# Up weights split once and kept in DRAM, in a chunked transformer block on one core

**Profile.** One profiled execution on the slowest core, in us unless ns is written; L12 is line 12 of the kernel. 1 busy time (PEld: TensorE's weight loads), 2 busy tenths in 40 slices (PEclk: granted clock), 3 DMA queues, 4 the chain that ended last, 5 costly groups with the idle time before them and its releaser, 6 DMA issues.

```text
span 2631.7 us, 32289 instructions
## 1 busy us (share of the span) xinstructions
PE 2615.2 (99%) x11772; PEld 2147.5 (82%) x11772; DVE 1606.7 (61%) x2211; ACT 808.6 (31%) x1405; POOL 1540.9 (59%) x1860
## 2 busy tenths in 40 slices
PE   9999999999999999999999999999999999999999
PEld 6888888888888888788888788888888888888887
DVE  8985879677967796767556601168745455401276
ACT  2542452444344533433232220023322222310021
POOL 6767223213321220589889853388988888743586
PEclk9999999999999999999999999999999999999999
DMA  7868787878787976354556674447444545754535
GB/s 279 312 248 323 272 321 260 291 256 317 263 288 253 320 268 237 134 173 160 184 176 219 216 296 159 152 144 276 150 149 144 169 147 170 262 194 145 172 133 176
DMA packets 275550, 579.60 MB, mean 220 GB/s; under 512 B 22976, under 2 KB 113344, under 8 KB 274752
## 3 DMA queue, kind: packets, MB, share of 16 engines
q1 hardware_dynamic: 244144, 493.64, 54.7%
q10 hardware_dynamic: 31248, 83.90, 8.3%
HBM read 422.25 MB, written 155.19 MB: 219 GB/s over the span
## 4 chain that ended last, share of the span: by engine, by line
PE 91%; DMA 3%; POOL 3%; DVE 2%; issue 1%; SPq 0%; ACT 0%; ACTq 0%; DVEq 0%
PE ps L1284 10%; PE ps L1507 10%; PE ps L1501 10%; PE ps L1503 10%; PE ps L1280 9%; PE ps L1281 9%; PE ps L1270 7%; PE ps L1272 7%; PE ps L1271 7%; PE ps L1338 2%; PE ps L1339 2%; PE ps L1342 2%; POOL w_lo L729 2%; DMA w_stage<-in_weights 2%; PE ps L1323 1%; PE ps L1320 1%
## 5 line engine op out<-in xcount | busy, mean ns | idle before, releaser
L729 POOL TENSOR_TENSOR w_lo<-w_stage,w_hi 128x256 fp32r<-128x256 f32 x1184 | 1016.9, 889 | 25.6
L725 POOL CAST w_hi<-w_stage 128x1024 fp32r<-128x1024 f32 (+2 forms) x320 | 350.6, 1096 | 532.0 <-DMA w_stage<-in_weights 346.1
L1501 PE MATMUL ps<-comb_hi,w_hi 128*128 128x512 f32 x1232 | 479.5, 389 | 1.7 <-DVE comb_lo L2045 1.4
L1503 PE MATMUL ps<-comb_lo,w_hi 128*128 128x512 f32 x1232 | 479.3, 389 | 0.0
L739 POOL TENSOR_TENSOR up_quad<-up_quad 128x128 f32<-128x128 f32 x88 | 43.9, 498 | 499.7 <-DMA up_quad<-in_up_quads 499.7
L1507 PE MATMUL ps<-comb_hi,w_lo 128*128 128x512 f32 x1232 | 330.3, 390 | 2.6 <-POOL w_lo L729 2.5
L1840 DVE SCALAR_TENSOR_TENSOR ps<-conv_in,col,ps 128x512 f32<-128x512 f32 x436 | 294.1, 747 | 0.8
L1507 PEld LDWEIGHTS ps<-comb_hi,w_lo 128*128 128x128 f32 x1232 | 230.6, 188 | 53.5 <-POOL w_lo L729 6.0
L1280 PE MATMUL ps<-ring_hi,w_hi 128*128 128x512 f32 x704 | 273.9, 389 | 0.0
L1281 PE MATMUL ps<-ring_lo,w_hi 128*128 128x512 f32 x704 | 273.9, 389 | 0.0
L1501 PEld LDWEIGHTS ps<-comb_hi,w_hi 128*128 128x128 f32 x1232 | 231.3, 188 | 50.6 <-DVE comb_lo L2045 1.9
(11 more groups left out here) (257 smaller groups left out, 4601.4 us busy)
## 6 DMA issues: line engine op xcount, KB each, us to landing
w_hi<-split_weights SPq DMA_DIRECT2D x138, 512.0 KB, 3.8
w_lo<-split_weights SPq DMA_DIRECT2D x138, 512.0 KB, 5.0
w_stage<-up_sums SPq DMA_DIRECT2D x176, 256.0 KB, 3.2
w_stage<-in_weights SPq DMA_DIRECT2D x86, 512.0 KB, 4.8
w_stage<-in_up_raw SPq DMA_DIRECT2D x132, 256.0 KB, 3.0
w_stage<-in_weights SPq DMA_DIRECT2D x64, 384.0 KB, 3.4
split_weights<-w_hi SPq DMA_DIRECT2D x46, 512.0 KB, 2.8
split_weights<-w_lo SPq DMA_DIRECT2D x46, 512.0 KB, 4.2
```

What stands on the lines that cost most here:

```text
L725: nc.gpsimd.tensor_copy(w_hi[:, slot, 0:many], w_stage[:, slot, 0:many]).then_inc(w_hi_ready, 1)
L729: last = nc.gpsimd.tensor_tensor(w_lo[:, slot, k:end], w_stage[:, slot, k:end], w_hi[:, slot, k:end].bitcast(F32), ALU.subtract)
L1501: nc.tensor.matmul(ps[:, bank], w_hi[:, slot, first + k], comb_hi[i][:, k], start=start and k == 0, stop=False, skip_group_check=True)
L1503: nc.tensor.matmul(ps[:, bank], w_hi[:, slot, first + k], comb_lo[i][:, k], start=False, stop=False, skip_group_check=True)
```

**Starting point.**

| what | value |
|---|---|
| profiled execution, its own time | 2633.52 us |
| its span | 2631.7 us |
| TensorE busy | 2615.2 us (99%), 11772 matmuls |
| GpSimd busy | 1540.9 us (59%) |
| granted TensorE clock | 1.00 in all stretches asked for |
| DMA | 579.60 MB, mean 220 GB/s |
| HBM | 422.25 MB read, 155.19 MB written |
| up phase of the first couple | from 1085 us, past 1499 us |
| up phase of the second couple | from before 1880 us to 2277 us |

**Task.**

```python
u = rms_norm(h, g_pre_ffn[i])
gate, val = jnp.split(u @ w_up[i], 2, axis=-1)      # w_up: 1024 x 5632
gate = causal_depthwise_conv(gate, ffn_dw_w[i], ffn_dw_b[i])
f = (jax.nn.gelu(gate, approximate=True) * val) @ w_down[i]
h = h + rms_norm(f, g_post_ffn[i])
```

**Modification.** The up blocks of the first couple are stored in both parts after their split, as the mixer's blocks of chunk 0 are. The second couple loads the two parts (512 KB each) rather than the 512 KB of raw tiles and sums, and GpSimd doesn't split them; TensorE waits there for the loads. `split_weights` grows from 54 blocks to 131. Nothing else in the order of loads or products differs.

```diff
-    _split = _b >= B_WP or _c == 0
-    _kept = _b < B_WP and _c == 0
+    _split = _b >= B_WP and not (_b >= B_UP and _c) or _c == 0
+    _kept = (_b < B_WP or _b >= B_UP) and _c == 0
...
+def kept_at(b):
+
+    return b if b < B_WP else B_WP + b - B_UP
...
-                if b >= B_UP:
+                if b >= B_UP and SPLIT[n]:
                     load_quad(2 * (b - B_UP), slot, 0)
                     load_quad(2 * (b - B_UP) + 1, slot, 1)
                 elif SPLIT[n]:
...
                 else:
                     sp.dma_start(w_hi[:, slot].bitcast(F32).rearrange("p k n -> p (k n)"),
-                                 split_weights[b, 0]).then_inc(w_loaded[slot], 16)
+                                 split_weights[kept_at(b), 0]).then_inc(w_loaded[slot], 16)
                     sp.dma_start(w_lo[:, slot].bitcast(F32).rearrange("p k n -> p (k n)"),
-                                 split_weights[b, 1]).then_inc(w_loaded[slot], 16)
+                                 split_weights[kept_at(b), 1]).then_inc(w_loaded[slot], 16)
...
-                sp.dma_start(split_weights[b, 0],
+                sp.dma_start(split_weights[kept_at(b), 0],
                              w_hi[:, slot].bitcast(F32).rearrange("p k n -> p (k n)")).then_inc(w_stored[slot], 16)
-                sp.dma_start(split_weights[b, 1],
+                sp.dma_start(split_weights[kept_at(b), 1],
                              w_lo[:, slot].bitcast(F32).rearrange("p k n -> p (k n)")).then_inc(w_stored[slot], 16)
...
-                rounded_there(a, b)
+                if a:
+                    ready(a, b)
+                else:
+                    rounded_there(a, b)
...
-    split_weights = nc.dram_tensor("split_weights", (B_WP, 2, P, 8 * P), F32, kind="Internal").ap()
+    split_weights = nc.dram_tensor("split_weights", (B_WP + UPS, 2, P, 8 * P), F32, kind="Internal").ap()
```

**Predicted.** The prediction took TensorE as the bound where the change acts, with 0 us gained in the second up phase; for the first up phase's stores it added 56 us to 2634 us, forecasting 2690 us, range 2648 to 2740 us.

**Outcome.** New time over old: 1.0317, so slower.

The change takes the kernel from 2633.95 to 2717.94 us (2715.04 to 2720.85, two runs); the ratio is 1.0317, with a 95% interval of 1.0292 to 1.0342. It is slower, and the time lies inside the range of the prediction.

What follows compares the result with a forecast made beforehand.

Steps and rivals of the forecast that it cites:

- the gain in the second up phase: Second up phase: about 170 us of GpSimd splitting per half goes, off the path as TensorE is the bound; gain 0 us.
- the reads there: Second up phase: 512 KB more read a block, some 97 GB/s on top of 154 to 164, should cost nothing.
- The step: First up phase: stores add 0.52 to DMA shares of 0.47 and 0.60, giving 0.99 and 1.12; 25 to 72 us more.
- The loop of store, load and split: First up phase: load queues behind a store, only then can GpSimd split; some 0.7 us a block, 77 times, 54 us.
- the two sums of the throughput: First up phase's two halves: 25 us more at a full DMA share, some 72 us more at nine tenths of it.
- The way to the other side: First up phase: three slots hide the stores as in chunk 0; only 3 us of idle time is won, giving 2631 us.

**Why the prediction was right on the range and half wrong on the cause.**

**The main cause.** The change costs 84 us because in the first up phase a load of weights no longer goes out when TensorE frees a slot. In SyncE's program it stands directly behind 1 MB of stores of an earlier block, which wait for GpSimd's split; then it lands in 5.0 to 5.1 us rather than 3.0 to 3.3, and the next split starts late. In the chain of waits this round trip took 6.1 us a block over five blocks, where TensorE needs 5.4. With one more slot for blocks 40 to 73 alone, and the store issued one block later there, all the bytes kept, those blocks went from 6.8 to 5.8 us and the kernel from 2717.94 to 2679.74 us.

**That the gain in the second up phase is 0 us was right.** TensorE made 884 matmuls in 200 us there before and after, though GpSimd's 172.65 us of work had gone. With the second couple put back to splitting, and the stores kept, the kernel took 2719.38 us.

**That the reads there cost nothing was right.** They raised the traffic to 249 GB/s at a share of 0.68, and TensorE was busy 200.00 of 200 us.

**That the phase takes 25 to 72 us more because the DMA engines are near their full share was wrong as a cause.** The step reckoned that the stores fill the DMA engines (0.99 and 1.12 of their time) and that their throughput sets the time. After the change the share was 0.85 to 0.89. Stores of the same size (75 instead of 77) that waited for nothing and held no slot, issued ahead of SyncE's wait for the slot, gave 2649.17 us against 2633.74, 15 us, while the phase moved 334 and 358 GB/s. With the load issued ahead of the store the share was lower still, 0.75 to 0.79, and the kernel slower, 2753.03 us. The rate of 367 GB/s at a full share, taken from chunk 0, was sound: with the fourth slot the core moved 370 GB/s at a share of 1.01. What failed was to take a demand near the full share for the limit.

**The loop of store, load and split, some 0.7 us more for a block, 77 times, or 54 us, had half of the mechanism and was mis-sized.** It had the load queue behind the store and the split wait for the load. It did not have that SyncE holds the load back until an earlier block is split (196.2 us of waits from 1100 to 1550 us), and no row gave its 0.7 us: it lies between the two sums of the throughput, whose cause was wrong. So it is partly luck that 56 us was forecast where 84 came, and that the time lies inside the range. Measured: 254 / 961 x 24 = 6.34 us a block over the first 40 blocks, where before it was 254 / 1111 x 24 = 5.49, and 6.84 us over the later 35, where before it was 160 / 691 x 24 = 5.56; 40 x 0.85 + 35 x 1.28 = 79 us, against the 81 us by which the end of the phase moved. The phase's other traffic grows there, which may be why the later blocks lose more: without the change it moved 162 GB/s in the first stretch and 201 in the second. No run separates that.

**The way to the other side, that the slots hide the stores as they do in chunk 0, did not come.** Chunk 0 runs the same order, and TensorE is busy 252.64 of 255 us in it. But there 42 blocks took 240 us, 5.7 us each, as TensorE has attention to do between them, and the split took 4.2 us a block rather than 4.7. In the up phase a block is followed by a block, and 5.4 us is all there is. Which of the two decides was not tested.

**The parts don't add.** The order and the waits with an eighth of the bytes cost 26 us (2660.61); there the loads went out late and landed in 3.3 to 3.4 us. The bytes without waits, issued before the slot is free, cost 15 us (2649.17); there the loads went out in time and landed in 4.3 to 5.4 us. Together that is 41 of 84. Each alone leaves the round trip near TensorE's pace; a late load that also lands late leaves it above. The same free stores issued directly ahead of each load, after the slot is free, show it without any wait for a split: 2709.76 us, 76 us more than without them. There the loads landed in 5.2 to 6.0 us, and to issue one took SyncE 1.2 us rather than 0.4, as it took 1.15 in the change.

The Trainium skill, "DMA: Bandwidth & Descriptors", section "Queues, rings and completion order", says that a DMA engine takes descriptors in the order of the ring, and that the increment of a semaphore lands only after every earlier write of that engine. By that rule a load behind 1 MB of stores is told landed only after them; the trace agrees: in none of the 58 blocks loaded between 1100 and 1480 us were both loads told landed ahead of a store that was issued before them, and the loads took 5.0 to 5.1 us against 3.0 to 3.3. No run separates the part of this order from the plain sharing of the engines.

**What stays open.** TensorE's clock fell in the waits. The granted clock of the 20 us stretches from 1080 to 1620 us fell below 1.00 in 12 of 27; it was 1.00 there before the change in all of 22 stretches up to 1520 us. The clock follows the waits and isn't their cause: from 1160 to 1180 us TensorE made 70 matmuls rather than 90 at a clock of 1.00. From 1085 to 1512 us before the change TensorE was busy 423.44 us, with 1858 matmuls; from 1085 to 1593 us after it 453.55 us, with 1860. So of the 81 us TensorE spent 51 idle and 30 on matmuls that took longer. That doesn't make 30 us the price of the clock: TensorE has only 16 of the 500 us of the chain that ended last there, so faster matmuls should for the most part only have waited longer. No run held the clock. The 46 us that the fourth slot didn't give back lie in large part in the 40 blocks that it didn't serve, which still took 254 / 975 x 24 = 6.25 us, 40 x 0.76 = 30 us; in the blocks that it served, 5.8 us is still above the 5.56 of before, at a DMA share of 1.01. The slot and the later store were not tried apart.

**What to carry to other kernels.**

Work taken off an engine that doesn't end a wait was worth nothing here, and what pays for it must be looked at in the phase that pays. For a rotation of few buffers, add up the round trip (issue, landing, conversion, store, in the order of the program that issues them) and divide it by the blocks that it spans; if that is above what the bound engine takes for a block, the traffic is too slow, as here at a DMA share of 0.85 to 0.89, before the DMA engines are full. Before putting a store into the queue and order that the next load uses, ask what the load will now stand behind.

**What the runs showed of the hardware that was not expected.**

After one wait of 3.1 us TensorE's clock stood at half. In the kernel after, the granted clock in windows of 4 us:

```profile
core 0: us, PE busy (x), PEclk, DMA share, GB/s
...
1516.00:1520.00 4.00, 4.00 (x18) 1.00 1.08 394
1520.00:1524.00 4.00, 0.94 (x3) 0.78 0.95 341
1524.00:1528.00 4.00, 2.89 (x7) 0.50 0.03 8
1528.00:1532.00 4.00, 3.82 (x9) 0.50 0.77 263
1532.00:1536.00 4.00, 4.00 (x18) 0.94 1.03 375
```

and the matmuls on both sides of the wait in the timeline (start, us, line, idle time before and its releaser):

```profile
1518.98 1.07 PE L1515 MATMUL ps<-comb_hi,w_lo 128*128 128x512 f32 x4
1523.11 0.79 PE L1509 MATMUL ps<-comb_hi,w_hi 128*128 128x512 f32 x1 [3.06 <-POOL w_hi L730]
1523.70 0.63 PE L1511 MATMUL ps<-comb_lo,w_hi 128*128 128x512 f32 x1
1524.13 0.63 PE L1509 MATMUL ps<-comb_hi,w_hi 128*128 128x512 f32 x1
```

After 3.06 us of idle time the clock stood at 0.50, the 1.2 GHz level, and matmuls started 0.43 us apart rather than 0.23; it was near 1.00 again in the window from 1532 us. So a late load can cost TensorE twice: the wait, and some slow matmuls after it.

Issuing a load directly behind 1 MB of stores kept SyncE 1.15 us in the median rather than 0.4, and 1.2 us behind stores that waited for nothing. It was 0.43 us with an eighth of the bytes stored, and 0.43 with the stores issued before the slot was free. In chunk 0, where a block is one load of 512 KB behind the same 1 MB, it was 0.41 us. What makes the difference is open.

The core moved 370 GB/s over 200 us in the run with four slots. The Trainium skill, "DMA: Bandwidth & Descriptors", section "Specifications", gives some 358 GB/s as the limit of HBM for a core, half of a stack's 716 GB/s; the measurement, with one core running the kernel, lies above it and decides.
